# One whole-tile subtraction instead of four pieces on GpSimd, in the inner feed-forward rounds

## The diff under test

The loop of GpSimd is cut into stretches. In each layer the rounds from the 29th to the 46th (54 quarters, nine groups' worth of the feed-forward) subtract a whole quarter in one instruction of 128 x 1024; the other rounds keep four pieces of 128 x 256. The signal to TensorE still comes after the whole quarter.

```diff
-            with pool.Fori(0, FRONT_Q // RING) as r:
-                for i in range(RING):
-                    pool.wait_ge(s_hi, r * RING + (i + 1))
-                    for j in range(LOW_PARTS):
-                        c = slice(j * QK * QC // LOW_PARTS, (j + 1) * QK * QC // LOW_PARTS)
-                        part = nc.gpsimd.tensor_tensor(w_lo[:, i, c], raw[:, i, c], w_hi[:, i, c].bitcast(F32), ALU.subtract)
-                    part.then_inc(s_lo, 1)
+            def rounds(first, last, parts):
+                with pool.Fori(first, last) as r:
+                    for i in range(RING):
+                        pool.wait_ge(s_hi, r * RING + (i + 1))
+                        for j in range(parts):
+                            c = slice(j * QK * QC // parts, (j + 1) * QK * QC // parts)
+                            part = nc.gpsimd.tensor_tensor(w_lo[:, i, c], raw[:, i, c], w_hi[:, i, c].bitcast(F32),
+                                                           ALU.subtract)
+                        part.then_inc(s_lo, 1)
+
+            per_layer, ff = LAYER_Q // RING, 6 * (FF_GROUPS - 1) // RING
+            for l in range(LAYERS):
+                rounds(l * per_layer, (l + 1) * per_layer - ff, LOW_PARTS)
+                rounds((l + 1) * per_layer - ff, (l + 1) * per_layer - 2, 1)
+                rounds((l + 1) * per_layer - 2, (l + 1) * per_layer, LOW_PARTS)
+            rounds(LAYERS * per_layer, FRONT_Q // RING, LOW_PARTS)
```

## The program it belongs to

```python
h = rms_norm(x, norm2_g)
x = x + (jax.nn.silu(h @ w_gate) * (h @ w_up)) @ w_down     # 1024 -> 2816 -> 1024
```

## Baseline

| | |
|---|---|
| time, median of 3 runs | 1624.04 us (1620.61 to 1632.1) |
| span of the profiled execution | 1618.2 us |
| TensorE matmuls busy | 1532.6 us (95%) |
| GpSimd busy | 1261.5 us (78%) |
| ScalarE busy | 715.2 us (44%) |
| VectorE busy | 696.8 us (43%) |
| TensorE, GpSimd busy in 400 to 420 us (feed-forward, first layer) | 20.00 us, 20.00 us |
| share of GpSimd's subtraction in the chain that ended last | 52% |

### Its profile

How to read it: one execution, slowest core, us unless ns; L and a number is a source line. 1 busy time by engine, 2 the same in 40 slices (tenths; PEclk the granted TensorE clock), 3 DMA queues, 4 the chain that set the end, 5 groups by cost and what they waited for, 6 DMA issues and landing times.

```text
span 1618.2 us, 21936 instructions
## 1 busy us (share of the span) xinstructions
PE 1532.6 (95%) x7018; PEld 1163.6 (72%) x7018; DVE 696.8 (43%) x1306; ACT 715.2 (44%) x879; POOL 1261.5 (78%) x1509
## 2 busy tenths in 40 slices
PE   7989999999999999989999998999999899999996
PEld 5767877788887777777788776878785656646634
DVE  3986844300127986844210036355544122122215
ACT  4544543544446544534544445546341422325323
POOL 7997898999999996969999997977591634529713
PEclk9999999999999999999999999998999999999998
DMA  6654454677765553445677664645364988899990
GB/s 223 214 176 117 132 157 141 195 217 220 216 199 169 165 155 106 143 133 153 203 212 214 183 220 133 186 140 166 92 204 144 350 331 323 340 382 398 396 363 39
DMA packets 95525, 333.83 MB, mean 206 GB/s; under 512 B 11136, under 2 KB 15760, under 8 KB 94384
## 3 DMA queue, kind: packets, MB, share of 16 engines
q1 hardware_dynamic: 88240, 307.26, 58.1%
q10 hardware_dynamic: 6048, 21.22, 3.8%
q0 software_dynamic: 1152, 4.19, 0.7%
HBM read 322.12 MB, written 21.00 MB: 212 GB/s over the span
## 4 chain that ended last, share of the span: by engine, by line
POOL 53%; PE 27%; issue 15%; DMA 2%; DVE 1%; ACT 1%; POOLq 1%; ACTq 0%; DVEq 0%; SPq 0%
POOL w_lo L1835 52%; PE bank L671 7%; PE bank L1178 6%; PE bank L1232 3%; PE bank L1175 3%; PE bank L1198 3%; PE bank L1248 2%; PE bank L1288 1%; DMA logits<-outputs_by_expert,tiny 1%; DMA arena<-in_experts 1%; POOL w_lo L1842 1%; ACT w_hi L1402 1%; POOLq L1830 1%; PE bank L1218 0%; PE bank L1073 0%
## 5 line engine op out<-in xcount | busy, mean ns | idle before, releaser
L1835 POOL TENSOR_TENSOR w_lo<-raw,w_hi 128x256 fp32r<-128x256 f32 x1416 | 1067.6, 795 | 139.0 <-ACT w_hi L1402 138.0
L671 PE MATMUL bank<-w_hi,hT 128*128 128x512 f32 x2240 | 716.2, 401 | 39.4 <-POOL w_lo L1835 11.8
L1402 ACT ACTIVATE w_hi<-raw 128x1024 fp32r<-128x1024 f32 x371 | 393.0, 1059 | 545.6 <-DMA raw<-in_stream 291.0
L671 PEld LDWEIGHTS bank<-w_hi,hT 128*128 128x128 f32 x2240 | 417.4, 191 | 142.5 <-POOL w_lo L1835 19.9
L671 PE MATMUL bank<-w_lo,hT 128*128 128x512 f32 x1120 | 443.3, 396 | 0.0
L671 PEld LDWEIGHTS bank<-w_lo,hT 128*128 128x128 f32 x1120 | 213.9, 191 | 47.3
L1842 POOL TENSOR_TENSOR w_lo<-arena,w_hi 128x1024 fp32r<-128x1024 f32 x61 | 144.6, 2385 | 129.8 <-ACT w_hi L1402 129.7
L982 PE MATMUL bank<-w_hi,mixT 128*128 128x512 f32 x352 | 109.9, 393 | 1.0 <-POOL w_lo L1835 1.0
L671 PE MATMUL bank<-w_hi,mixT 128*128 128x512 f32 x288 | 91.6, 399 | 3.9 <-POOL w_lo L1835 2.6
L1402 ACT ACTIVATE w_hi<-arena 128x1024 fp32r<-128x1024 f32 x61 | 63.9, 1057 | 59.4 <-PE bank L1178 31.1
L2246 DVE SCALAR_TENSOR_TENSOR arena<-bank,tiny,arena 128x256 f32<-128x256 f32 x44 | 21.1, 483 | 155.5 <-ACT arena L1558 143.0
(11 more groups left out here) (392 smaller groups left out, 1928.3 us busy)
## 6 DMA issues: line engine op xcount, KB each, us to landing
raw<-in_stream SPq DMA_DIRECT2D x357, 512.0 KB, 3.6
arena<-in_experts SPq DMA_DIRECT2D x154, 512.0 KB, 11.1
raw<-in_experts SPq DMA_DIRECT2D x38, 512.0 KB, 9.5
rows_by_expert<-in_blank ACTq DMA_DIRECT2D x56, 128.0 KB, 3.3
arena<-in_stream SPq DMA_DIRECT2D x9, 512.0 KB, 13.2
gates<-rows_by_expert SPq DMA_DIRECT2D x3, 1024.0 KB, 7.7
outputs_by_expert<-xn ACTq DMA_DIRECT2D x3, 1024.0 KB, 8.4
bias_skewed<-bias_windows SPq DMA_DIRECT2D x4, 512.0 KB, 4.8
```

Of the source, the lines that this page charges most:

```text
L671: mm = pe.matmul(LIN[t][:, :], lhs[:, a, k0 + k, t * P:(t + 1) * P], w[:, k, :], start=(k0 + k == 0 and n == 0), stop=(k0 + k == nk - 1 an ...
L1402: act.activation(w_hi[:, s, :], src, ACT.Copy).then_inc(s_hi, 1)
L1835: part = nc.gpsimd.tensor_tensor(w_lo[:, i, c], raw[:, i, c], w_hi[:, i, c].bitcast(F32), ALU.subtract)
```

## Expected

The prediction took TensorE, at 16.8 us per group over 18 groups, to bound the inner feed-forward, with GpSimd level beside it. Only 3 us of waits could go: 1624 - 3 = 1621 us, range 1609 to 1630 us.

## Timing with the edit

New time over old: 0.9946, so faster.

The kernel with whole pieces took 1615.09 us (median of 9 runs, 1610.51 to 1617.1), the kernel before 1624.85 us (9 runs, 1618.68 to 1632.1) beside it: a ratio of 0.9946, 95% interval 0.9923 to 0.9969, or 5 to 12.5 us faster. The profiled executions are one of 1620.61 us (span 1618.2) before and one of 1616.19 us (span 1614.4) after, 4.4 us apart, so that the two traces show only part of the difference between the medians. Every ratio here goes by the fast runs of each kernel, which leaves out one run (1639.88 us, with the granted clock at 0.977 against 0.978 to 0.987 in the others of its kernel).

What follows compares the result with a forecast made beforehand.

Steps and rivals of the forecast that it cites:

- What sets the pace: Inner feed-forward: TensorE sets the pace at 16.8 us per group of six quarters, GpSimd level at 16.8 us.
- The saving on GpSimd: Changed feed-forward quarters: GpSimd falls from 2.79 to 2.39 us each, 43 us over 108 quarters, nearly all off the path.
- The gain: Inner feed-forward: 3 us of waits can be gained, perhaps a few tenths more where the stretch begins and ends.
- the 3 us: Waits for GpSimd in the feed-forward: TensorE about 1 us in the first layer, its weight loads 2.1 us in the second.
- the sum: Whole kernel: 1624 us less 3 us of waits gives 1621 us.
- The other side: Seven loops or held-up VectorE stall TensorE 1.7 us at each of 18 groups: 31 us, 1655 us; over 1% slower: 0.07.

## Review

### Why the prediction was right in direction and too small in size

**What sets the pace.** The prediction held that TensorE, at 16.8 us per group of six quarters of weights (tiles of 128 x 1024), sets the pace in the inner feed-forward with GpSimd level beside it. That held: TensorE's step of three matmuls takes 0.68 us after as before. And GpSimd was indeed level. When it also subtracted 256 columns a quarter that nobody needs, it took 3.05 us a quarter, most groups took 18.3 us, and the kernel 1647.27 us.

**The saving on GpSimd.** It was given as 0.4 us a quarter, 43 us in all, nearly all of it off the path. Its busy time in these subtractions fell by 43.5 us, and 38 us came back as waits. ScalarE was to wait then for TensorE's use of the ring instead of for the loads. That came true in part: in 330 to 470 us the waits before its rounding went from 71.7 us for loads and none for TensorE to 47.1 us and 22.5 us.

**The gain.** The prediction held that only the 3 us in which TensorE waited for GpSimd could be gained. This term was too small: the measured gain is 5 to 12.5 us (medians 9.8 us apart). The 3 us were the waits that one execution of 1620.6 us showed, one of the faster ones of that kernel, and the sum had no price for what the 0.4 us are worth as a reserve. That reserve is the main cause of the measured gain. Before, GpSimd needed 2.79 us a quarter, as long as TensorE, and finished the median quarter only 0.3 us before TensorE needed it. With whole pieces it needs 2.39 us and finishes about 1.5 us ahead. When the whole pieces were kept and the reserve alone was taken away, by 128 columns of work that nobody needs, the kernel took 1622.11 us, ratio 0.9991 to the kernel before (0.9967 to 1.0014): the gain was gone, within an interval that leaves room for a third of a percent. When two pieces left a smaller reserve (2.53 us a quarter), it took 1615.82 us, ratio 0.9963. The 1615.09 us lie in the range that was given, 1609 to 1630 us, by the width of that range; no term of the sum led there.

**How the reserve pays.** With four pieces a late load that cost GpSimd 1.03 us made one step of TensorE 1.70 us long instead of 0.68. With whole pieces a wait of 2.08 us for a load cost TensorE 0.1 us, but another of 3.9 us, at the start of the stretch, still cost it 1.4 us. When 144 extra stores made loads later, four pieces took 1644.9 us and whole ones 1624.24 us. That late loads can be paid for in this way is shown by these stores; that they make up the whole gain without the stores is argued.

**The other side.** The strongest way to a loss was that the cut into seven loops, or whole pieces that hold up VectorE, would cost 31 us. The cut alone, with four pieces, took 1624.31 us, 1.0001 to 1.0048 of the kernel before, so it costs 0.24%, at most 0.48%. VectorE's two operations kept their medians of 484 and 692 ns, and the longest of each took 486 and 693 ns before, 485 and 693 ns after. The Trainium skill, "SBUF — State Buffer", section "Who interferes with whom", says that a VectorE instruction with at most one input in SBUF, outside the two-port modes, does not contend with GpSimd; both operations here read one tensor from a PSUM bank and one from SBUF (the first also a small column of factors). By that rule longer pieces on GpSimd would not hold them up, and the trace agrees: the durations did not move while GpSimd's pieces went from 0.745 to 2.40 us.

**What stays open.** The two profiled executions differ by 4.4 us, and in the changed quarters by only 1.2 us. That the slower executions of the kernel before lose more in the same place is not shown, since none of them was profiled. So the traces do not say where most of the 9.8 us between the medians was saved. Nor does any run tell apart GpSimd's catching up and the buffer's earlier next load, as both come with the shorter subtraction. Part of the spread goes with the granted clock: the twelve executions with four pieces and the cut lie at 1617 to 1622 us with a mean clock of 0.981 to 0.984, and at 1627 to 1632 us with 0.979 to 0.982. In the profiled executions before and after, the granted clock was 1.00 (2.4 GHz) in both layers' inner feed-forward (316 to 480 and 790 to 950 us), so there it slowed nothing down.

### What to carry to other kernels

When a feeding engine takes as long per item as the engine it feeds, the waits in one trace can understate what a faster feeder is worth, as they did here (3 us of waits, 5 to 12.5 us gained): the feeder has no reserve for a late load. Its time also counts in the round of each buffer, from one load to the next, so add that round up as well and compare it with what the fed engine needs for as many items as there are buffers. Look for an engine without idle time beside a busy bottleneck, and at the spread of the runs; here a feeder 10 to 15% faster paid 0.4 to 0.5%, and one 9% slower cost 1.6%. To tell pace from form, keep the new form and put the old time back as idle work.

### What the runs showed of the hardware

A subtraction on GpSimd took 461, 745, 1293 and 2398 ns for 128, 256, 512 and 1024 columns of 128 partitions, about 0.18 us plus 2.16 ns a column; one after another starts nearly 50 ns before the end recorded for the last (27 pieces of 745 ns in 18.86 us). What I had not expected is how unevenly 512 KB loads arrive, although the DMA engines were busy only 0.67 to 0.77 of the time in 320 to 460 us before. Over the changed quarters a load took 3.3 to 6.1 us from issue to landing before, and up to 7.17 us after. ScalarE's wait for one, 1.5 us in the mean (69.6 us over 46 waits in 320 to 460 us before), reached 3.0 us. And 72 more stores of 128 KB a layer raised what the changed quarters took beyond 18 x 16.8 us from 3.1 to 10.2 us even with whole pieces.
